# Twelve convolution tiles of a hybrid layer's input projection, from three narrow products to one wide and one narrow product

**Profiler page.** One profiled execution on the slowest core, in us unless ns is written; L12 is line 12 of the kernel. 1 busy time (PEld: TensorE's weight loads), 2 busy tenths in 40 slices (PEclk: granted clock), 3 DMA queues, 4 the chain that ended last, 5 costly groups with the idle time before them and its releaser, 6 DMA issues.

```text
span 533.5 us, 8948 instructions
## 1 busy us (share of the span) xinstructions
PE 524.2 (98%) x3085; PEld 456.2 (86%) x3085; DVE 451.9 (85%) x717; ACT 375.6 (70%) x639; POOL 60.6 (11%) x102
## 2 busy tenths in 40 slices
PE   8999999999999999999999999999999999999995
PEld 6998888888889879998888788899888888888894
DVE  6898999999999884877788756779899999999975
ACT  6866677667677574767997864676577776776754
POOL 1002000000000300442532102000000000000015
PEclk9999999999999999999999999999999999999999
DMA  9877656587565546567635254427655676555602
GB/s 266 313 237 246 181 177 213 177 255 236 177 215 179 178 115 208 161 214 250 238 118 199 79 165 152 158 80 238 215 186 169 218 236 218 173 167 168 219 2 79
DMA packets 69965, 99.68 MB, mean 187 GB/s; under 512 B 1941, under 2 KB 55393, under 8 KB 69938
## 3 DMA queue, kind: packets, MB, share of 16 engines
q1 hardware_dynamic: 68336, 94.48, 54.7%
q0 software_dynamic: 1456, 4.59, 2.6%
q10 hardware_dynamic: 146, 0.27, 0.1%
HBM read 98.27 MB, written 1.06 MB: 186 GB/s over the span
## 4 chain that ended last, share of the span: by engine, by line
PE 87%; ACT 5%; DMA 3%; DVE 2%; issue 1%; SPq 1%; POOL 0%; POOLq 0%; ACTq 0%; DVEq 0%
PE bank L2093 22%; PE bank L2119 15%; PE bank L1946 12%; PE bank L2096 11%; PE bank L1948 11%; PE bank L1947 11%; DMA raw<-in_w_in 2%; ACT decay L1110 1%; ACT w_hi L724 1%; PE bank L2199 1%; DMA x<-in_x 1%; SPq L448 1%; ACT xbc L1128 1%; PE bank L2388 1%; DVE w_lo L1286 0%
## 5 line engine op out<-in xcount | busy, mean ns | idle before, releaser
L1286 DVE TENSOR_TENSOR w_lo<-raw,w_hi 128x1024 fp32r<-128x1024 f32 x126 | 153.8, 1224 | 30.6 <-ACT w_hi L724 30.2
L724 ACT ACTIVATE w_hi<-raw 128x1024 fp32r<-128x1024 f32 x126 | 130.5, 1052 | 14.3 <-PE bank L1948 10.2
L2093 PE MATMUL bank<-hT_both,w_hi 128*128 128x512 f32 x512 | 127.7, 391 | 0.1
L2093 PEld LDWEIGHTS bank<-hT_both,w_hi 128*128 128x128 f32 x512 | 93.8, 188 | 22.5 <-issue 3.1
L2096 PEld LDWEIGHTS bank<-hT_both,w_lo 128*128 128x128 f32 x512 | 69.8, 190 | 5.1
L2096 PE MATMUL bank<-hT_both,w_lo 128*128 128x256 f32 x512 | 71.4, 282 | 0.0
L909 ACT ACTIVATE conv_acc<-bank 128x512 f32<-128x512 f32 x64 | 38.4, 599 | 42.4 <-PE bank L2096 42.4
L1946 PE MATMUL bank<-w_hi,hT_both 128*128 128x512 f32 (+1 forms) x176 | 66.0, 375 | 1.3 <-DVE hT_both L1381 0.9
L1946 PE MATMUL bank<-hT_both,w_hi 128*128 128x256 f32 x224 | 63.8, 285 | 0.0
L1948 PE MATMUL bank<-w_hi,hT_both 128*128 128x512 f32 (+1 forms) x176 | 63.6, 361 | 0.0
L1947 PE MATMUL bank<-w_lo,hT_both 128*128 128x512 f32 (+1 forms) x176 | 63.5, 361 | 0.0
(11 more groups left out here) (308 smaller groups left out, 962.1 us busy)
## 6 DMA issues: line engine op xcount, KB each, us to landing
raw<-in_ffn_w SPq DMA_DIRECT2D x54, 1024.0 KB, 5.4
raw<-in_w_in SPq DMA_DIRECT2D x16, 1024.0 KB, 5.6
kv_tok<-in_ffn_w SPq DMA_DIRECT2D x10, 1024.0 KB, 6.0
raw<-in_w_out SPq DMA_DIRECT2D x6, 1024.0 KB, 4.9
x<-in_x SPq DMA_DIRECT2D x4, 256.0 KB, 3.9
kv_tok<-in_ffn_w SPq DMA_DIRECT2D x4, 256.0 KB, 5.0
z_silu<-in_ffn_w SPq DMA_DIRECT2D x4, 256.0 KB, 5.4
norm_w<-cs_heads POOLq DMA_DIRECT2D x2, 512.0 KB, 6.0
```

The lines of the kernel that those rows point to most:

```text
L724: act.activation(by_tile(dst) if columns else dst, src, ACT.Copy).then_inc(hi_ready, 1)
L1286: dve.tensor_tensor(lo, src, hi, ALU.subtract).then_inc(half_ready, 1)
L2093: pe.matmul(bank[:, GU_BANK, :], w_cols(slot, k)[0], hT_both[:, k, :, :].rearrange("p j l -> p (j l)"), start=k == 0, stop=k == KD - 1, sk ...
```

**Old kernel.**

- time, median of 3: 535.39 us
- span of the profiled execution: 533.5 us
- PE busy in the span: 524.2 us (98%)
- DVE busy: 451.9 us (85%)
- ACT busy: 375.6 us (70%)
- chain that ended last: PE 87%, ACT 5%, DMA 3%, DVE 2%
- stage of the convolution tiles, 205.65 to 243.40 us: busy: PE 37.75, DVE 26.84, ACT 23.94, POOL 12.23 us
- granted TensorE clock in that stage: 1.00
- next stage, 243.40 to 254.20: share of the DMA engines: 0.93
- 254.20 to 281.00: busy: PE 26.59, ACT 26.68, DVE 22.39 us

**Reference program.**

```python
proj = h @ w_in[l]
q, k, v, z, xBC, dt_raw = jnp.split(proj, SPLIT_POINTS, axis=-1)
...
y = lax.conv_general_dilated(u, w[:, None, :], window_strides=(1,), padding=[(CONV_K - 1, 0)], ...)
return y + b                                   # CONV_K = 4
...
xBC = jax.nn.silu(causal_depthwise_conv(xBC, conv_w, conv_b))
```

**Modification.** The high part of the weights now meets both parts of the activations in one matmul of 512 columns: the first 256 columns of the bank hold high x high, the other 256 high x low. Then the low part of the weights meets the high part of the activations in 256 columns, added to the second half. ScalarE copies the second half of the bank to SBUF, VectorE adds the first half to it, and all four taps read this sum in SBUF (in tiles that later hold q and k) in place of PSUM. TensorE's wait for a free bank is on the sum, no longer on the taps. In a turn of ScalarE the copy comes before the split of the weights and the first tap after it; in a turn of VectorE the addition comes first.

```diff
+        conv_sum = q_tok[:, :, :].rearrange("p t (j l) -> p (t j) l", j=2)
+        conv_cross = k_tok[:, 0, :].rearrange("p (j l) -> p j l", j=2)
...
+            def conv_copy(j):
+
+                act.wait_ge(half_used, M_CONV + j + 1)
+                if j >= 2:
+                    act.wait_ge(conv_summed, j - 1)
+                act.activation(conv_cross[:, j % 2, :], bank[:, conv_bank(j), SEQ:], ACT.Copy).then_inc(conv_copied, 1)
+
             def first_tap(j):
 
-                act.wait_ge(half_used, M_CONV + j + 1)
+                act.wait_ge(conv_summed, j + 1)
                 if j == 0:
                     act.wait_ge(conv_p_ready, 1)
                 if j >= 4:
                     act.wait_ge(xbc_ready, j - 3)
                 c = CONV_ORDER[j]
-                act.activation(conv_acc[:, j % 4, :], bank[:, conv_bank(j), 0:SEQ], ACT.Identity,
+                act.activation(conv_acc[:, j % 4, :], conv_sum[:, j % 4, :], ACT.Identity,
                                bias=conv_p[:, TAPS, c:c + 1], scale=conv_p[:, TAPS - 1, c:c + 1]).then_inc(tap_ready, 1)
...
             for m in range(5, MIX_HALVES):
                 if m < 17:
-                    first_tap(m - 5)
+                    conv_copy(m - 5)
...
                 for split in splits(m):
                     mix_hi(split)
+                if m < 17:
+                    first_tap(m - 5)
...
+            def conv_add(j):
+
+                dve.wait_ge(conv_copied, j + 1)
+                dve.tensor_tensor(conv_sum[:, j % 4, :], bank[:, conv_bank(j), 0:SEQ], conv_cross[:, j % 2, :],
+                                  ALU.add).then_inc(conv_summed, 1)
+
             def conv_taps(j0):
...
-                        acc, u, c = conv_acc[:, j % 4, :], bank[:, conv_bank(j), :], CONV_ORDER[j]
+                        acc, u, c = conv_acc[:, j % 4, :], conv_sum[:, j % 4, :], CONV_ORDER[j]
...
             for m in range(5, MIX_HALVES):
+                if m < 17:
+                    if m >= 9:
+                        dve.wait_ge(taps_done, m - 8)
+                    conv_add(m - 5)
...
+            def wide_columns(slot, dst):
+
+                for k in range(KD):
+                    pe.matmul(dst, w_cols(slot, k)[0], hT_both[:, k, :, :].rearrange("p j l -> p (j l)"),
+                              start=k == 0, stop=k == KD - 1, skip_group_check=True)
+                for k in range(KD):
+                    last = pe.matmul(dst[:, SEQ:], w_cols(slot, k)[1], hT_hi[:, k, :], start=False,
+                                     stop=k == KD - 1, skip_group_check=True)
+                return last
...
             def conv_half(j):
                 pe.wait_ge(half_ready, MIX_HALF0 + M_CONV + j + 1)
                 if j >= 4:
-                    pe.wait_ge(taps_done, j - 3)
+                    pe.wait_ge(conv_summed, j - 3)
                 if j in (2, 3):
                     pe.wait_ge(proj_out, j - 1)
-                columns_product(mix_half(M_CONV + j)[1], bank[:, conv_bank(j), :]).then_inc(half_used, 1)
+                wide_columns(mix_half(M_CONV + j)[1], bank[:, conv_bank(j), :]).then_inc(half_used, 1)
...
                 if m == M_CHUNK["q"]:
-                    pe.wait_ge(taps_done, 10)
+                    pe.wait_ge(conv_summed, 10)
                 if m == M_CHUNK["k"]:
-                    pe.wait_ge(taps_done, 12)
+                    pe.wait_ge(conv_summed, 12)
```

More of the change, by code:

```diff
@@ L301, in build @@
         tap_ready = sem("tap_ready")
+        conv_copied = sem("conv_copied")
+        conv_summed = sem("conv_summed")
         taps_done = sem("taps_done")
@@ L2091, in wide_gate_or_up @@
                     pe.wait_ge(halves_copied, 2 * wide_tile(n, i, odd) + kind)
[L2092 to L2097, removed]
+                last = wide_columns(slot, bank[:, GU_BANK, :])
                 last.then_inc(up_done if kind else gate_done, 1)
```

**Effect.** About level: a run takes 0.38% more time than it did.

The changed kernel takes 537.66 us (median of five runs, 536.36 to 538.04) against 535.3 us: a ratio of 1.0038 with a 95% interval from 1.0026 to 1.0049. It is slower by 0.38%, and the time lies outside the predicted range.

A forecast was written before the change was run, and what follows sets the result against it. TensorE was taken to bound the convolution stage; faster tiles save 0.8 to 1.3 us over twelve, additions and copies lie beside the path, and about 1.0 us survives: 534.4 us against 535.3, range 533.3 to 535.8.

The forecast's parts named there:

- a wide tile saves 0.07 to 0.11 us: Convolution stage, TensorE: a tile falls from 2.88 us to about 2.81, saving 0.8 to 1.3 us over twelve tiles.
- the gain that was forecast: Whole kernel: about 1.0 us of TensorE's saving in the convolution stage was expected to survive, giving 534.4 us.
- the additions lie beside the path because neither engine fills up: Convolution stage of 37.5 us: VectorE, busy 26.8, gets net 3.1 us; ScalarE, busy 23.9, gets twelve copies; neither fills up.
- taps from SBUF cost 418 ns in place of 472: VectorE's 36 convolution taps: each drops from 472 ns to about 418 when reading SBUF alone, returning 1.9 us.
- VectorE's net addition: Convolution stage: twelve additions of 421 ns, 5.1 us, less 1.9 us from cheaper taps, were put at net 3.1 us.
- the half microsecond put for them: ScalarE in the convolution stage: each of its twelve added copies was put at about half a microsecond.
- The way to the other side: Later splits delay the next weights' load by VectorE's net 3.1 us and TensorE waits: 537.5 us; slower had chance 0.14.
- the work behind the stage moves forward with TensorE: After the convolution: the 10.57 us weight load and ScalarE's work to 277 us move forward with TensorE, less one addition.

**Why the prediction was wrong.**

Forecast were 534.4 us and most likely a gain or no difference; measured were 537.66 us, 0.38% slower than before. The main cause: in the order in which the change puts them, ScalarE and VectorE wait for each other, so that a round for two tiles takes 6.12 us where TensorE needs 5.59; the round falls behind, and TensorE stands 2.17 us before a small copy of VectorE and then works for some 3.4 us at half the clock. With the same work, but the first tap of every second tile moved to ScalarE's next turn, the kernel took 534.41 us against 535.43 before (ratio 0.9982, 0.9972 to 0.9991).

- **That a wide tile saves 0.07 to 0.11 us: right.** It takes 2.79 us against 2.88. In three other orders of the same work, in which TensorE does not wait in the stage, it took 36.45 to 36.49 us against 37.48: 1.0 us, the gain that was forecast.
- **That the additions lie beside the path because neither engine fills up: this step failed.** It added busy times over the stage: VectorE 26.8 us plus 3.1 in 37.5. Such a sum looks roomy, for in the 27.5 us before 232.5 VectorE was busy for 20.15 and ScalarE for 18.59; but the stage begins without taps, and once they run, VectorE's work for two tiles is 5.30 us of TensorE's 5.59 (measured in the order that works, where VectorE has no idle time). So the room was 0.29 us a pair, and the round through both queues takes more than that. In every second tile ScalarE comes to a first tap whose addition VectorE can only do after six taps of the pair before. ScalarE waits 1.98 us there with the next copy and split behind it, and VectorE then waits 0.62 us for these. Before, the first tap read PSUM and waited for TensorE alone (0.53 to 1.06 us in the three tiles from 226 to 233 us): ScalarE was there first.
- **The rule behind it.** The page "TensorE: Matmul & The Clock Gate" of the Trainium skill (architectural detail, engine queue depths) says that ScalarE and VectorE work their queues strictly in order. The trace agrees: the tile that TensorE ended at 229.09 us was copied only at 232.34, behind the first tap that stood until 231.53.
- **Where it reaches the end.** ScalarE's copies are 2.17 us behind their tiles after two loads of ScalarE's function tables, then 2.72 and 3.25 us: 0.53 more a pair. With the six first taps moved, the table loads are there too, and the copies are 1.42, 0.74 and 0.49 us behind. Four banks take turns, and in the tiles TensorE does not wait. It waits where it needs something that VectorE issues behind the additions: before, the copies of the cumulative sum ended at 236.06 us and the transposes that read them began at 237.15; after, they ended at 238.94, when TensorE had been done with its tile for over 2 us. A kernel for the time alone, with narrow matmuls as before the change and all copies and additions, whose sums are not those of the convolution, lost time too: a wait of 1.49 us at the same place, 537.22 us. So neither the wide form nor the size of its gain is to blame.
- **One exposed wait hid others.** With the copies of the cumulative sum moved ahead of the taps, TensorE no longer waited there, and the stage took 36.45 us; but it then waited 1.1 us for a SiLU and 1.4 us for VectorE's inputs of the state products behind the stage, and the kernel took 537.47 us. What helped was to shorten the round itself without delaying the last taps.
- **The clock was a term that the sum did not have.** With nine idle matmuls in the wait, which start nothing earlier, the clock stayed at 1.00, the stage of the profiled execution was 1.6 us shorter, and the kernel took 536.65 us, 1.0 us less in the median. The intervals of the two ratios overlap, so that the trace shows this term and the median only suggests its size. What is left, 1.2 us over the kernel before, agrees with the wait of 2.2 us less the gain of 1.0.
- **That taps from SBUF cost 418 ns in place of 472: wrong.** They cost 477. The price was taken from a tensor_tensor on SBUF, another operation. VectorE's net addition was 5.2 us (12 x 0.419 + 36 x 0.005) and not 3.1. This did not decide the outcome: at this price the better order still took 5.30 us a round, and six taps at 418 ns would make the changed order's round some 5.77 us (an estimate, 6.12 - 6 x 0.059), still over 5.59. ScalarE's copies were cheaper than the half microsecond put for them, 0.37 us.
- **The way to the other side** was named with nearly the right time, 537.5 us, but by luck, for the place was wrong: it put the wait at the next load of weights and counted VectorE's net work. No wait for that load bound TensorE; in the order that works the load started at 243.23 us, 0.4 us earlier than in the kernel before.
- **That the work behind the stage moves forward with TensorE: right, but tight.** With all taps and SiLU one or two turns later the stage was short as well (36.46 us), and the kernel still took 536.3 us, because the last taps came late for the transposes of x and the state products (waits of 0.7 and 0.8 us). With only the six first taps moved, 534.41 us, it held.

**What to carry to other kernels.**

Before work is put on two engines that have room by their busy times, take the busy time of one round of the loop and not of the whole stage. Then write down each engine's order and follow that round: what each instruction waits for, and what stands behind it while it waits. If the round through both queues is longer than the pace of the engine that bounds the stage, the slack is not there, whatever the busy share of the stage says; moving one waiting instruction behind the ones that could run may be all that it takes. Look for the lateness at the small side products too, since a wait there can also cost the clock.

**What the runs showed of the hardware.**

- One standstill of TensorE of 2.17 us was followed by some 3.4 us at a granted clock of 0.50 (239.4 to 242.8 us); with 1.49 us, in the kernel with narrow matmuls, the profile shows 1.00 throughout the 5 us behind it. Matmuls on the identity matrix in the wait kept the clock at 1.00. Each is one profiled execution; the mean clocks of the changed kernel's five runs, 0.993 to 0.999, leave it open whether the clock falls in every one.
- A scalar_tensor_tensor of 253 to 255 columns cost nearly the same with one operand in PSUM (472 ns) and with it in SBUF (477 ns), the other operand being in SBUF both times; ScalarE's first tap of 256 columns got dearer, from 563 to 596 ns on the mean. The page "VectorE: DVE Perf Modes" of the Trainium skill (the errata's cycle table) gives VectorE 62 cycles less for a source in SBUF than for one in PSUM, an estimate of 65 ns a tap at the 0.96 GHz that it names. The taps here do not show it, and the measurement decides.
